# Hybrid decoder block on eight cores: bf16 copies of 24 MLP weight units, operand reloads one per quad, earlier first loads of the second quad, norm sums placed behind whole 128-token key tiles

## The diff under test

Five edits. (1) 24 of the 64 units of w_ff are copied to DRAM as bf16 (wc), in 48 halves, one for each 8 tiles, behind the 16 copies of w_out that are already made so; the quads of these units read the copy. (2) The seven loads of rh go out one per quad in the last layer-2 slice of the first pass, where they went out together ahead of it. (3) Three of the four first blocks of the second quad are loaded ahead of two waits (on sqe_set and acc_set) instead of behind them. (4) The norm sum goes behind all 16 matmuls of a 128-token key tile, not behind the first 6. (5) Six gate tiles move so that each of the last six attention steps, which have no query tile, gets one more.

```diff
@@ -58,7 +58,7 @@
     done = 0
     for s in range(STEPS):
         q = [("q", s + QLEAD)] if s + QLEAD < STEPS else []
-        want = (s + 1) * (NG - TAIL) // STEPS
+        want = (s + 1) * (NG - TAIL - QLEAD) // STEPS + max(0, s + 1 - (STEPS - QLEAD))
         rows.append((q, [("g", i) for i in range(done, want)]))
         done = want
     jobs = list(first)
@@ -124,6 +124,7 @@
 NVST, NVST2, NOST = 4, 8, 6
 NXR, NX2 = 3, 4
 CACHE_FROM = 40
+COPIED = list(range(16)) + list(range(56, 64))
 
 
 
@@ -182,10 +183,10 @@
     def tick_cache():
         n = cache_n[0] - CACHE_FROM
         cache_n[0] += 1
-        if n < 0 or n % 8 or n >= 8 * NCH:
+        if n < 0 or n % 8 or n >= 8 * NCH + 16 * len(COPIED):
             return
         c = Job()
-        c.i = n // 8
+        c.i, c.r = (n // 8, 0) if n < 8 * NCH else (NCH + n // 16 - NCH // 2, n // 8 % 2)
         c.pace = list(p.fills)
         p.tick("cache_in", 16)
         p.add("cache", c)
@@ -586,7 +587,7 @@
     marks.half0 = [o.bank for o in oj[:32]][-1]
 
 
-    assert p.count["cache_in"] == 16 * NCH
+    assert p.count["cache_in"] == 16 * NCH + 32 * len(COPIED)
     fq, yq = [], {}
 
     def quad(layer, ps, sl, i, between=None):
@@ -617,6 +618,8 @@
         if between is not None and between < 32:
             p.add("p1load", between)
         p.add("quad", q)
+        if ps == 0 and sl == 3 and layer == 2 and i < 7:
+            p.add("h2load", (fq[-1], PRODUCTS[i]))
         if q.prev and q.prev.layer == 2 and q.prev.sl == 3:
             p.add("ystore", q.prev)
 
@@ -633,8 +636,6 @@
                         p.add("stats_split", 2 + k)
                     if k == 2:
                         stats(1, 1, 7)
-                if ps == 0 and sl == 3 and layer == 1:
-                    p.add("h2load", fq[-1])
     p.add("quad_tail", quads[-1])
     p.add("ylast", quads[-1])
     p.quads = quads
@@ -695,6 +696,7 @@
     vn["a2"] = dram("vn_a2", [8, TEXT, 128], BF16, "Internal")
     gz = dram("gz", [32, 128, TOWN], F32, "Internal")
     oTd = dram("oTd", [24, 128, TOWN], BF16, "Internal")
+    wc = dram("wc", [len(COPIED), 128, 4, 1024], BF16, "Internal")
     woc = dram("woc", [NCH, 128, 2048], BF16, "Internal")
     h2c = dram("h2c", [7, 128, 8, 512], BF16, "Internal")
     x2s = dram("x2s", [NCH, 128, TOWN], F32, "Internal")
@@ -946,10 +948,9 @@
                         e.dma_start(out=yacc[:, c, :], in_=x2s[c, :, 1024:2048]).then_inc(y_in[j.i], 16)
             elif kind == "h2load":
                 w.wait_ge(p1_out, 16 * 32)
-                for x in PRODUCTS:
-                    b, n = j.f[x]
-                    w.wait_ge(filled[b], n)
-                    e.dma_start(out=rh[x][:, :, :], in_=h2c[x - 1]).then_inc(h2_in[x - 1], 16)
+                q, x = j
+                w.wait_ge(filled[q.f[x][0]], q.f[x][1])
+                e.dma_start(out=rh[x][:, :, :], in_=h2c[x - 1]).then_inc(h2_in[x - 1], 16)
             elif kind == "ylast":
                 i = j.i
                 for x, c, t in ((3, i, 512), (7, i + 8, 512), (2, i, 0), (4, i + 8, 0)):
@@ -983,7 +984,7 @@
                 if j.after:
                     w.wait_ge(filled[j.after[0]], j.after[1])
                 if j.i >= NPIECE + 2 * NCH:
-                    w.wait_ge(cache_in, 16 * NCH)
+                    w.wait_ge(cache_in, 16 * NCH + 32 * len(COPIED))
                 if j.first:
                     w.wait_ge(x_norm, 32)
                     for b, n in j.first:
@@ -992,7 +993,12 @@
             elif kind == "cache":
                 for b, n in enumerate(j.pace):
                     w.wait_ge(filled[b], n)
-                e.dma_start(out=woc[j.i], in_=w_out[j.i]).then_inc(cache_in, 16)
+                if j.i < NCH:
+                    e.dma_start(out=woc[j.i], in_=w_out[j.i]).then_inc(cache_in, 16)
+                else:
+                    rows = slice(64 * j.r, 64 * j.r + 64)
+                    e.dma_start(out=wc[j.i - NCH][rows, :, :], in_=w_ff[COPIED[j.i - NCH]][rows, :, :]).then_inc(
+                        cache_in, 16)
             elif kind == "g_tail":
                 b, n = j.bank
                 w.wait_ge(drained[b], n)
@@ -1005,13 +1011,13 @@
             elif kind == "prod":
                 q, x = j.q, j.x
                 if q.k == 0 and x == 1:
-                    x2_stored(w)
                     for b, c in mk.out:
                         w.wait_ge(drained[b], c)
+                    for i in range(3):
+                        ws_load(e, p.quads[1], i)
                     w.wait_ge(sqe_set, 64)
                     w.wait_ge(acc_set, 60)
-                    for i in range(4):
-                        ws_load(e, p.quads[1], i)
+                    ws_load(e, p.quads[1], 3)
                 for i in range(4):
                     if FREED[i] == x and q.k + 2 < len(p.quads):
                         w.wait_ge(filled[q.f[x][0]], q.f[x][1])
@@ -1023,7 +1029,8 @@
 
     def ws_load(e, q, i):
         block = (0, 3, 2, 1)[i]
-        e.dma_start(out=ws[q.k % 2][i][:], in_=w_ff[q.unit][:, block, :]).then_inc(ws_in[q.k % 2][i], 16)
+        src = wc[COPIED.index(q.unit)] if q.unit in COPIED else w_ff[q.unit]
+        e.dma_start(out=ws[q.k % 2][i][:], in_=src[:, block, :]).then_inc(ws_in[q.k % 2][i], 16)
 
     def quad_added(w, q):
         for x in (2, 3, 4, 5, 7):
@@ -1566,12 +1573,13 @@
                         w.wait_ge(drained[c], m)
                     w.wait_ge(hb_set, 1)
                 last = j.kind == "k" and j.last
-                for k in (range(6) if kind == "f_head" else range(6, NCH)):
+                cut = NCH if j.n == 128 else 6
+                for k in (range(cut) if kind == "f_head" else range(cut, NCH)):
                     ins = e.matmul(psum[b][:, 0:j.n], lhsT=wt[j.piece.s][:, 128 * k:128 * k + 128],
                                    rhs=hB[:, k, :] if last else hsl(k, j.t0, j.n), start=(k == 0),
                                    stop=(k == NCH - 1))
-                if kind == "f_tail":
-                    ins.then_inc(filled[b], 1)
+                    if k == NCH - 1:
+                        ins.then_inc(filled[b], 1)
             elif kind == "f_norm":
                 b, n = j.nbank
                 w.wait_ge(ones_set, 1)
```

## The computation

```python
h = rmsnorm(x, norm1_g)
proj = h @ w_in                       # 2048 -> 15872: q, k, v of mixer A (24 heads), of B (16 heads, 2 kv), two gates
qa, ka = rmsnorm per head of 128      # likewise qb, kb
o_a = denominator-weighted sum of three dilated sliding-window attentions (128,1) (512,4) (2048,16)
o_b = sliding-window (128) grouped-query attention with sinks
merged = sigmoid(gate_a) * (o_a @ w_branch_a) + sigmoid(gate_b) * (o_b @ w_branch_b)
x = x + merged @ w_out
h2 = rmsnorm(x, norm2_g)
x = x + square(relu(h2 @ w_ff1)) @ w_ff2      # 2048 -> 8192 -> 2048
```

## Where the time went without the edit

| what | value |
|---|---|
| time, median of 3 (lowest to highest) | 4494.45 us (4491.7 to 4495.57) |
| the profiled execution's own time | 4493.87 us |
| its span (slowest core, core 2) | 4492.3 us |
| spans of the eight cores | 4476.5 to 4492.3 us |
| granted TensorE clock, core 2 | 0.996 |
| PE busy | 4380.1 us (98%) |
| VectorE, ScalarE, GpSimd busy | 50%, 39%, 10% |
| chain that ended last | PE 92%, DMA 4% |
| software DMA queue: bytes, time of its packets as a share of 16 engines | 270.59 MB, 37.7% |
| hardware DMA queue: the same | 243.96 MB, 19.6% |

### One profiled run, no edit

One profiled execution on the slowest core, in us unless ns is written; L12 is line 12 of the kernel. 1 busy time (PEld: TensorE's weight loads), 2 busy tenths in 40 slices (PEclk: granted clock), 3 DMA queues, 4 the chain that ended last, 5 costly groups with the idle time before them and its releaser, 6 DMA issues.

```text
span 4492.3 us, 69155 instructions; the slowest of 8 cores (4476.5 to 4492.3 us)
## 1 busy us (share of the span) xinstructions
PE 4380.1 (98%) x22386; PEld 2110.4 (47%) x22834; DVE 2256.1 (50%) x3182; ACT 1740.9 (39%) x3064; POOL 450.4 (10%) x848
## 2 busy tenths in 40 slices
PE   6999999999999999999999999999999989999999
PEld 3544445454455555555544444444444434444444
DVE  3446661012566666666624433656665444544545
ACT  4434441024555555555522222152332514243341
POOL 0000000000000000000010000111111111111111
PEclk9999999999999999999999999999999999999999
DMA  8673333442344444444286755878776697666667
GB/s 208 168 134 71 77 83 65 77 101 64 77 108 96 106 95 111 98 102 103 62 217 149 139 134 157 202 110 128 127 124 88 106 217 135 86 88 88 87 88 145
DMA packets 312603, 519.00 MB, mean 116 GB/s; under 512 B 131136, under 2 KB 159808, under 8 KB 304832
## 3 DMA queue, kind: packets, MB, share of 16 engines
q0 software_dynamic: 111552, 270.59, 37.7%
q1 hardware_dynamic: 200704, 243.96, 19.6%
HBM read 617.60 MB, written 125.44 MB: 165 GB/s over the span
## 4 chain that ended last, share of the span: by engine, by line
PE 92%; DMA 4%; issue 1%; ACT 1%; DVE 1%; SPq 0%; DVEq 0%; ACTq 0%; POOL 0%; POOLq 0%
PE bank L1686 32%; PE bank L1570 23%; PE bank L1557 11%; PE bank L1588 10%; PE bank L1638 5%; PE bank L1647 3%; PE bank L1630 2%; PE bank L1602 2%; DMA ws<-w_ff 2%; PE bank L1580 2%; PE bank L1617 2%; DMA xr<-xT 1%; DMA xt<-xe 1%; PE bank L1540 1%; PE bank L1622 0%
## 5 line engine op out<-in xcount | busy, mean ns | idle before, releaser
L1570 PE MATMUL bank<-hO,w 128*128 128x512 bf16 x3694 | 856.4, 379 | 4.4
L1686 PE MATMUL bank<-ru,ws 128*128 128x512 bf16 x3512 | 776.7, 381 | 17.2 <-DVE ws L1515 13.5
L1686 PE MATMUL bank<-rh,ws 128*128 128x512 bf16 x3513 | 775.4, 380 | 17.1 <-DVE ws L1451 11.1
L1686 PEld LDWEIGHTS bank<-ru,ws 128*128 128x128 bf16 x3584 | 351.7, 98 | 441.1 <-issue 22.6
L1686 PEld LDWEIGHTS bank<-rh,ws 128*128 128x128 bf16 x3584 | 350.9, 98 | 440.0 <-issue 20.6
L1570 PEld LDWEIGHTS bank<-hO,w 128*128 128x128 bf16 x3776 | 362.3, 98 | 405.8
L1588 PE MATMUL bank<-hO,w 128*128 128x512 bf16 x2009 | 476.2, 380 | 4.1
L1290 DVE SCALAR_TENSOR_TENSOR kst<-bank,gvec_s,rb 128x512 bf16<-128x512 f32 (+1 forms) x154 | 293.2, 1904 | 262.3 <-ACT rb L1078 262.3
L1026 POOL DMA_DIRECT2D ws<-w_ff x512 | 271.3, 530 | 1318.9 <-PE bank L1686 797.2
L1069 ACT ACTIVATE sq<-bank 128x512 bf16<-128x512 f32 x314 | 184.0, 586 | 394.6 <-PE bank L1570 389.9
L1588 PEld LDWEIGHTS bank<-hO,w 128*128 128x128 bf16 x2048 | 200.7, 98 | 229.3 <-issue 2.2
(11 more groups left out here) (134 smaller groups left out, 4636.4 us busy)
## 6 DMA issues: line engine op xcount, KB each, us to landing
ws<-w_ff POOLq DMA_DIRECT2D x512, 256.0 KB, 4.5
w<-w_in POOLq DMA_DIRECT2D x112, 512.0 KB, 7.2
xt<-xe SPq DMA_DIRECT2D x32, 1024.0 KB, 5.6
gz<-zst POOLq DMA_DIRECT2D x128, 256.0 KB, 2.9
gt<-gz SPq DMA_DIRECT2D x128, 256.0 KB, 5.9
vn_a<-vst SPq DMA_DIRECT2D x138, 128.0 KB, 2.1
w<-woc POOLq DMA_DIRECT2D x32, 512.0 KB, 5.5
xr<-xT SPq DMA_DIRECT2D x64, 256.0 KB, 5.3
```

The lines of the kernel that those rows point to most:

```text
L1570: ins = e.matmul(psum[b][:, 0:j.n], lhsT=wt[j.piece.s][:, 128 * k:128 * k + 128], rhs=hB[:, k, :] if last else hsl(k, j.t0, j.n), start=(k ...
L1686: ins = e.matmul(psum[b][:, :], lhsT=ws[q.k % 2][i][:, 128 * k:128 * k + 128], rhs=(rh if q.layer == 1 else ru)[x][:, k, :], start=(k == 0 ...
```

## Measured

New time over old: 0.9961, so close to no change.

The change makes the kernel faster by 0.39%: the ratio to the kernel before is 0.9961, with a 95% interval of 0.9946 to 0.9976. Its three times are 4474.5, 4474.7 and 4477.9 us, against the 4455 us (4438 to 4474) of the prediction. In some executions of every kernel here one die or both ran at a lower granted clock and took some per cent longer; these executions, and these cores, are left out of all that follows (with them the plain median of seven executions of the changed kernel is 4649.89 us).

A forecast was written before the change was run, and what follows sets the result against it. TensorE was taken to bound the kernel, so only idle stretches and lowered clock could be won back. Terms of 22, 6, 5 and 6 us, with copies free, made 39 us: 4455 us, range 4438 to 4474.

The forecast's parts named there:

- The term for that stretch: End of the first MLP pass: spreading the seven rh loads, with bf16 weights, wins 22 of 28 us lost.
- The second quad: Start of the MLP's second quad, losing about 8 us: three first blocks loaded earlier should win 6 us.
- The norm sums: Norm sums wait 9.6 us in 18 waits: ten more matmuls ahead of a sum should take 6 us.
- The gate tiles: Last attention steps idle 5.5 us of 102: six more gate tiles should fill perhaps 5 us.
- The copies, priced at nothing: 48 added copies of 512 KB during projections and attention, where DMA has room (0.41 busy): no cost.
- Its way to the slower side: Copies hold up weight and key loads behind them, 1 us each: 48 us, ending at 4503; slower had chance 0.03.

## Afterwards

### Why the prediction was right on the direction and wrong on the size

The forecast was 39 us, from 4494 to 4455; the change won 0.39%, about 17 us (20 between the two medians of three). The cause of the gain is one of the five edits: reading 24 units of weights from bf16 copies. With the copies alone the old kernel took 4470.5 to 4473.4 us, 0.9955 times the time before (0.9940 to 0.9971), against 0.9961 for all five edits. With the four others and no copies it took 1.0024 times. With the copies made but not read, and the loads of the second pass's operands (rh) together as before, it took 1.0009 times (0.9997 to 1.0021), so neither the making nor the new tensor in DRAM is the cause, but the reading.

**How the copies work.** Where the MLP's first pass ends, output stores, residual loads, the rh loads and the weight blocks fell together, and the DMA engines were busy for 0.93 of the time (core 5, 3570 to 3770 us). Over the MLP of the kernel before, the packets of a block from float32 put 2,048 bytes each into SBUF in a mean of 229 to 234 ns, core by core; with the copies alone, packets of 4,096 bytes from bf16 took 218 to 232 ns (the trace's DMA records). A block from a copy, 64 packets instead of 128, so costs the engines half as much. It is not that larger packets are cheaper: in the projections of the kernel before, core 2, packets of 4,096 bytes that were cast from float32 (w_in) took a mean of 410 ns. With the copies alone the share fell to 0.70 at 208 instead of 200 GB/s. The MLP runs as 128 quads, counted from 0, of seven products of eight matmuls; a quad takes 12.09 us at full pace, and what it takes beyond that is lost. Quads 56 to 69 lost 0.7 us instead of 22.6, as a median over the cores. The Trainium skill, in "DMA: Bandwidth & Descriptors", section "Issuing engines are not separate DMA queues", says that DMAs of all issuing engines run on the same 16 engines and interleave. The trace agrees: on core 2 before, both queues' transfers together kept the engines busy for 0.95 of the time from 3590 to 3780 us, and a weight block of GpSimd's queue issued there took up to 24.2 us to land, where the median of all is 4.5.

**The term for that stretch, 22 of 28 us, had the hole right and one of its two means wrong.** The prediction put the hole down to the seven rh loads issued together and expected spreading them one per quad to empty it, with bf16 in support. It won 11.4 us (22.6 to 11.2). The hole was also read on one core: core 2 lost 28.2 us there, the median core 22.6. The spread was a loss: putting the loads together again in the changed kernel lowered these quads' loss from 11.2 to 3.4 us, and where the copies were not read, from 25.0 to 20.0. The spread did end the stall of quad 57 (9.1 us before, 7.6 with the loads together and unread copies, 0 with them spread). But five of the seven loads then stood in SyncE's queue behind a wait for an output store, in turns of 17 to 20 us on core 2. The last rh load went out as the quad that needs it, number 64, began, and TensorE waited 6.3 us for it. With the same loads issued in five turns instead of seven, quad 64 lost nothing and quads 56 to 69 only 3.7 us. What the prediction left out was to follow the queue turn by turn to the last load's deadline.

**The second quad, 6 us for three of its blocks loaded earlier, was right in size.** It lost 7.8 us before and 0.8 after (quads 0 to 2 together 8.3 and 1.3). It took two edits: with the copies alone it lost 6.0 us, with earlier blocks and the copies not read, or not made, 2.4 to 3.5. In the kernel without copies the first quad lost 5.9 us as well, so that quads 0 to 2 won nearly nothing there (7.9); why it did so in that kernel alone is open. The edit also drops a wait for the stores of the residual (x2) that stood ahead of all four blocks; what that is worth by itself was not tried.

**The norm sums, 6 of 9.6 us, won nothing.** A norm sum is the matmul that adds up the squares of the projection tile before it, and it waits for ScalarE to make them; the edit puts it behind all 16 matmuls of a 128-token tile instead of the first 6. The wait went from one sum to the next. TensorE's timeline around a 128-token tile of core 2, before and after (start us, us, matmuls; in brackets the idle time ahead):

```profile
978.99 0.50 PE L1570 MATMUL bank<-hB,w 128*128 128x128 bf16 x6
980.10 0.38 PE L1580 MATMUL bank<-sq,ones_s 128*128 128x512 bf16 x1 [0.61 <-ACT sq L1069]
980.31 0.72 PE L1570 MATMUL bank<-hB,w 128*128 128x128 bf16 x10
980.87 1.46 PE L1570 MATMUL bank<-hO,w 128*128 128x512 bf16 x6
982.40 0.22 PE L1580 MATMUL bank<-sq,ones_s 128*128 128x128 bf16 x1
```

```profile
985.11 1.06 PE L1578 MATMUL bank<-hB,w 128*128 128x128 bf16 x16
986.23 0.38 PE L1588 MATMUL bank<-sq,ones_s 128*128 128x512 bf16 x1
986.44 1.46 PE L1578 MATMUL bank<-hO,w 128*128 128x512 bf16 x6
988.49 0.22 PE L1588 MATMUL bank<-sq,ones_s 128*128 128x128 bf16 x1 [0.59 <-ACT sq L1076]
```

Before, the sum of the 512-token tile waited 0.61 us behind six short matmuls, and the ten that followed gave ScalarE time for the short tile's square. After, those ten stand ahead of the first sum, which no longer waits, and the short tile's own sum waits 0.59 us in its place. So it went in all nine places with a 128-token tile on core 2 (5.5 us in sum before and after); the other waits stand elsewhere. The matmuls were not more, only placed otherwise.

**The gate tiles, 5 us, won nothing that can be seen.** The forecast was that one more gate tile in each of the last six attention steps would fill their idle time. From the first scores to the last of the attention's value products it took 1124.6 us before and 1125.7 after, and 1125.2 with the copies alone, where the gate tiles stay. TensorE's waits in the last steps on core 2, before and after (total us, times, longest us), each with a window over them (length, busy time of each engine, clock, DMA share, GB/s), after also the window from the end of the 2.8 us wait:

```profile
PE bank L1617 <- DVE ost L1329: 4.5, 3, 1.9
PE bank L1602 <- ACT Pexp L1107: 0.3, 1, 0.3
2255.00:2285.00 30.00, 27.67 (x171) 14.26 (x173) 15.29 (x26) 14.77 (x26) 4.34 (x8) 0.94 0.70 199
```

```profile
PE bank L1610 <- ACT Pexp L1114: 2.8, 1, 2.8
PE bank L1625 <- DVE ost L1336: 1.6, 1, 1.6
2255.00:2285.00 30.00, 25.46 (x147) 12.98 (x147) 9.81 (x16) 8.66 (x16) 3.79 (x7) 0.89 0.46 136
2263.60:2270.40 6.80, 5.14 (x24) 2.71 (x25) 5.33 (x9) 3.93 (x7) 1.60 (x3) 0.50 0.42 108
```

The tiles filled two of the three waits for VectorE, but the wait for ScalarE's exponentials grew, so that the steps idle for 3.5 us instead of 4.9 (medians over the cores). As that wait ended, the granted clock fell to its lower level (0.50, that is 1.2 GHz) for 6.8 us on core 2, where it had fallen for 3.4 us before. Over the cores the medians are 6.8 us after and 0.0 before; in the kernels with the tiles moved they are 3.4 to 6.8, and 0.0 with the copies alone. At half the clock 6.8 us cost 3.4, more than the 1.4 us of idle time won.

**The copies, priced at nothing, cost 4 us** before the attention: the first scores start at 1156.4 us instead of 1152.4, at 1156.1 with the copies alone, and at 1152.1 with none. Most of it is one wait for a late value store (4.6 us on core 2 after, 3.5 as a median), where the DMA engines were busy for 0.85 of the 32 us from 928 to 960 instead of 0.61 (core 2, before and after, as windows):

```profile
928.00:960.00 32.00, 31.95 (x268) 26.05 (x267) 3.67 (x9) 3.19 (x8) 2.12 (x4) 1.00 0.61 106
```

```profile
928.00:960.00 32.00, 27.41 (x225) 21.79 (x224) 3.13 (x7) 2.83 (x7) 3.16 (x6) 1.00 0.85 126
```

The prediction took the room for the copies from a row in the attention, with the engines busy for 0.41 of the time; 19 of the 48 copies go out, on core 2, in the projections before it. Its way to the slower side, copies that hold up weight and key loads, was near the mechanism, with a value store in their place and a twelfth of the 48 us.

So of 39 us about 11 are missing where the first pass ends (8 of them are the spread's, by the kernel with the loads together), 11 on two edits that won nothing, and 4 on the copies' price, while the second quad brought 1 more. That makes 14. The median of the cores' spans fell by 16 us (4484.8 to 4468.8) and the slowest core's by as much; medians of parts do not add up exactly.

### What to carry to other kernels

Where DMA engines are full, ask what a byte at its destination costs them: here a cast from float32 on the way made a block twice as dear, and copies made once, earlier, freed the full stretch at a price of 4 us. Spreading a burst over a queue that also waits for other work trades contention for a deadline; follow that queue turn by turn to the last load and the instruction that needs it. Matmuls put ahead of a wait are taken from behind it: look at the next wait before counting the win. And read a hole on several cores, not on the slowest alone.

### What the runs showed of the hardware that was not expected

A weight packet's time went with the bytes it read (worked out from the types), not with those it wrote. Packets that read 4,096 bytes took about as long whether they cast them to 2,048 (229 to 234 ns, w_ff over the MLP of the kernel before) or not (218 to 232 ns, the copies alone; 243 ns for the bf16 copy of w_out, 2617 to 2833 us on core 2 before). Packets that read 8,192 bytes of w_in and cast them to 4,096 took 410 ns.

The kernel that makes no copies ran the MLP in 1593.5 us (median over the cores), and the one that makes and does not read them in 1577.9, with the same instructions in that stage. The packets do not show why: a block's took a mean of 229 to 236 ns in the first and 227 to 234 in the second, core by core. The two differ in the copies made before the MLP and in the size of one DRAM tensor, and so perhaps in where others lie; that was not tried, and the cause stays open.
